# A second convolution accumulator, and the back-end interleaved with the next unit's convolution

## The edit

H becomes two buffers, chosen by the unit's parity. The two ScalarE passes that copy and square H move from the convolution to the head of the back-end. Thread B now interleaves the convolution of unit u, two steps to one, with the back-end and then the output tiles of unit u-1. The space comes from the input ring XS, which goes from 4 tiles to 3 and is loaded one tile ahead instead of two; the weights are therefore staged through fewer slots. A factor 0.5 that GpSimd applied to the loaded weights is folded into a scale (GPh), and the preamble's work of GpSimd on Wpw and Dg goes to VectorE.

```diff
-        NXS = 4
+        NXS = 3
-        H = sb("H", [128, 4, ST], F32)
+        H2 = [sb("H_%d" % i, [128, 4, ST], F32) for i in range(2)]
...
-        S.op("pool", lambda e: e.tensor_scalar(out=Win[:, :, OA:OB], in0=Win[:, :, OA:OB], scalar1=0.5, scalar2=None, op0=ALU.mult),
-             reads=["Win"], writes=["Win"])
-        stgA = XS[:, 0:4, :]
-        for kv in range(2):
-            dma(stgA[kv * 64:(kv + 1) * 64, :, :], w_out[kv * 256:(kv + 1) * 256, :].rearrange("(g d) n -> d g n", d=64),
-                [], xsn(0, 4) if kv == 0 else ["XSw"])
...
+        for gp in range(2):
+            stgA = XS[:, 0:2, :]
+            for kv in range(2):
+                dma(stgA[kv * 64:(kv + 1) * 64, :, :],
+                    w_out[kv * 256 + gp * 128:kv * 256 + (gp + 1) * 128, :].rearrange("(g d) n -> d g n", d=64),
+                    [], ALLXS if kv == 0 else ["XSw"])
...
         for hh in range(2):
-            stgC = XS[:, 2 * hh:2 * hh + 2, :]
-            nm = xsn(2 * hh, 2 * hh + 2)
+            stgC = XS[:, 0:2, :]
...
-        S.op("pool", lambda e: e.tensor_copy(out=Wpw[:], in_=stgP), reads=xsn(0, 2), writes=["Wpw"])
+        S.op("dve", lambda e: e.tensor_copy(out=Wpw[:], in_=stgP), reads=ALLXS, writes=["Wpw"])
         for j in range(4):
             for tau in range(NPE):
-                eng = "act" if (j * NPE + tau) % 2 == 0 else "pool"
+                eng = "act" if (j * NPE + tau) % 2 == 0 else "dve"
...
-                ensure_loaded(g, ahead=2)
+                ensure_loaded(g, ahead=1)
...
         def conv_gen(u):
+            H = H2[u["par"]]
+            hn = lambda j: "H%d_%d" % (u["par"], j)
...
-                S.op("act", lambda e, j=j: e.copy(out=h_of(HB, j), in_=h_of(H, j)), reads=["H%d" % j], writes=["HB%d" % j])
-                S.op("act", lambda e, j=j: e.activation(out=h_of(SQ, j), in_=h_of(H, j), func=AF.Square), reads=["H%d" % j], writes=["SQ%d" % j])
...
         def back_gen(u):
+            H = H2[par]
+            hn = lambda j: "H%d_%d" % (par, j)
+            for j in range(4):
+                S.op("act", lambda e, j=j: e.copy(out=HB[:, j, 0:T], in_=H[:, j, 0:T]), reads=[hn(j)], writes=["HB%d" % j])
+                S.op("act", lambda e, j=j: e.activation(out=SQ[:, j, 0:T], in_=H[:, j, 0:T], func=AF.Square), reads=[hn(j)], writes=["SQ%d" % j])
+            yield None
...
         def B_all():
-            pend = None
+            prev = None
             for u in units:
                 i = u["i"]
                 yield ("need", "A_done%d" % i)
-                yield from interleave(conv_gen(u), pend, n1=2)
+                yield from interleave(conv_gen(u), prev, n1=2)
                 yield ("flag", "conv_done%d" % i)
-                if pend is not None:
-                    yield ("flag", "out_done%d" % (i - 1))
-                yield from back_gen(u)
-                pend = out_gen(u)
-            yield from pend
-            yield ("flag", "out_done%d" % (len(units) - 1))
+                prev = chain(back_gen(u), out_gen(u), one(("flag", "out_done%d" % i)))
+            yield from prev
```

More of the change, by code:

```diff
@@ L233, in build_program @@
         GP = sb("GP", [128, 8], F32)
+        GPh = sb("GPh", [128, 8], F32)
         GA = sb("GA", [128, 4], F32)
@@ L271, in rsqrt_act @@
                  reads=[tmpname], writes=writes)
-        xsn = lambda lo, hi: ["XS%d" % i for i in range(lo, hi)]
+        ALLXS = ["XS0", "XS1", "XS1a", "XS1b", "XS2"]
         dma(XS[:, 0, 0:128], c_ident[:, :], [], ["XS0"])
@@ L330, in build_program @@
         HC = D_IN // 2
+        S.op("dve", lambda e: e.tensor_scalar(out=GPh[:], in0=GP[:], scalar1=0.5, scalar2=None, op0=ALU.mult), reads=["GP"], writes=["GP"])
+        xsflat = XS[:].rearrange("p a b -> p (a b)")
         for k in range(8):
             gk = GP[:, k:k + 1]
+            gkh = GPh[:, k:k + 1]
             for ch in range(2):
-                names = xsn(2 * ch, 2 * ch + 2)
-                stg = XS[:, 2 * ch:2 * ch + 2, :].rearrange("p a b -> p (a b)")[:, 0:HC]
+                names = ["XS0", "XS1a"] if ch == 0 else ["XS1b", "XS2"]
+                stg = xsflat[:, 0:HC] if ch == 0 else xsflat[:, 1536:1536 + HC]
                 c0 = ch * HC
@@ L345, in build_program @@
                          reads=rd, writes=["Win"])
-                    S.op("act", lambda e, stg=stg, k=k, gk=gk: e.activation(out=Win[:, k, OA:HC], in_=stg[:, OA:HC], func=AF.Copy, scale=gk),
+                    S.op("act", lambda e, stg=stg, k=k, gkh=gkh: e.activation(out=Win[:, k, OA:HC], in_=stg[:, OA:HC], func=AF.Copy, scale=gkh),
                          reads=rd, writes=["Win"])
                 else:
-                    S.op("act", lambda e, stg=stg, k=k, gk=gk: e.activation(out=Win[:, k, HC:OB], in_=stg[:, 0:OB - HC], func=AF.Copy, scale=gk),
+                    S.op("act", lambda e, stg=stg, k=k, gkh=gkh: e.activation(out=Win[:, k, HC:OB], in_=stg[:, 0:OB - HC], func=AF.Copy, scale=gkh),
                          reads=rd, writes=["Win"])
@@ L354, in build_program @@
                          reads=rd, writes=["Win"])
-        S.op("pool", lambda e: e.tensor_scalar(out=Win[:, :, OA:OB], in0=Win[:, :, OA:OB], scalar1=0.5, scalar2=None, op0=ALU.mult),
-             reads=["Win"], writes=["Win"])
-        stgA = XS[:, 0:4, :]
-        for kv in range(2):
-            dma(stgA[kv * 64:(kv + 1) * 64, :, :], w_out[kv * 256:(kv + 1) * 256, :].rearrange("(g d) n -> d g n", d=64),
-                [], xsn(0, 4) if kv == 0 else ["XSw"])
-        for g in range(4):
-            S.op("act", lambda e, g=g: e.activation(out=WoA[:, g, :], in_=stgA[:, g, :], func=AF.Copy, scale=GA[:, g:g + 1]),
-                 reads=xsn(0, 4) + ["XSw", "GA"], writes=["WoA", "XSw"])
+        for gp in range(2):
[4 more added lines that the diff above has]
+                    [], ALLXS if kv == 0 else ["XSw"])
+            for gl in range(2):
+                g = gp * 2 + gl
+                S.op("act", lambda e, g=g, gl=gl, stgA=stgA: e.activation(out=WoA[:, g, :], in_=stgA[:, gl, :], func=AF.Copy, scale=GA[:, g:g + 1]),
+                     reads=ALLXS + ["XSw", "GA"], writes=["WoA", "XSw"])
         for hh in range(2):
-            stgC = XS[:, 2 * hh:2 * hh + 2, :]
-            nm = xsn(2 * hh, 2 * hh + 2)
-            dma(stgC, w_out[512 + hh * 256:512 + (hh + 1) * 256, :].rearrange("(j p) n -> p j n", p=128), [], nm)
+            stgC = XS[:, 0:2, :]
+            dma(stgC, w_out[512 + hh * 256:512 + (hh + 1) * 256, :].rearrange("(j p) n -> p j n", p=128), [], ALLXS)
             for jl in range(2):
@@ L370, in build_program @@
                 S.op("dve", lambda e, j=j, jl=jl, stgC=stgC: e.tensor_scalar(out=WoC[:, j, :], in0=stgC[:, jl, :], scalar1=PV[:, j, 33:34], scalar2=None, op0=ALU.mult),
-                     reads=nm + ["PV"], writes=["WoC"])
+                     reads=ALLXS + ["PV"], writes=["WoC"])
         stgP = XS[:, 0:2, :].rearrange("p a (j n) -> p (a j) n", n=512)
-        dma(stgP, w_pw.rearrange("(j p) n -> p j n", p=128), [], xsn(0, 2))
-        S.op("pool", lambda e: e.tensor_copy(out=Wpw[:], in_=stgP), reads=xsn(0, 2), writes=["Wpw"])
+        dma(stgP, w_pw.rearrange("(j p) n -> p j n", p=128), [], ALLXS)
+        S.op("dve", lambda e: e.tensor_copy(out=Wpw[:], in_=stgP), reads=ALLXS, writes=["Wpw"])
         for j in range(4):
             for tau in range(NPE):
-                eng = "act" if (j * NPE + tau) % 2 == 0 else "pool"
+                eng = "act" if (j * NPE + tau) % 2 == 0 else "dve"
                 if eng == "act":
@@ L381, in build_program @@
                 else:
-                    S.op("pool", lambda e, j=j, tau=tau: e.tensor_scalar(out=Dg[:, j * NPE + tau, :], in0=identf[:, :], scalar1=PV[:, j, tau:tau + 1], scalar2=None, op0=ALU.mult),
+                    S.op("dve", lambda e, j=j, tau=tau: e.tensor_scalar(out=Dg[:, j * NPE + tau, :], in0=identf[:, :], scalar1=PV[:, j, tau:tau + 1], scalar2=None, op0=ALU.mult),
                          reads=["identf", "PV"], writes=["Dg"])
@@ L575, in ensure_loaded @@
                 g = ring["issued"]
-                dma(XS[:, g % NXS, :], tiles[g], [], ["XS%d" % (g % NXS)])
+                sl = g % NXS
+                dma(XS[:, sl, :], tiles[g], [], ["XS%d" % sl] + (["XS1a", "XS1b"] if sl == 1 else []))
                 ring["issued"] += 1
@@ L737, in conv_gen @@
                     out=h_of(H, j), in0=u_of(j, NPE), scalar=PV[:, j, NPE:NPE + 1], in1=c_of(j), op0=ALU.mult, op1=ALU.add),
-                    reads=["U", "PV", "pz%d" % (j % 2)], writes=["H%d" % j])
+                    reads=["U", "PV", "pz%d" % (j % 2)], writes=[hn(j)])
                 for tau in range(NPE + 1, CW):
@@ L741, in conv_gen @@
                         out=h_of(H, j), in0=u_of(j, tau), scalar=PV[:, j, tau:tau + 1], in1=h_of(H, j), op0=ALU.mult, op1=ALU.add),
-                        reads=["U", "PV", "H%d" % j], writes=["H%d" % j])
+                        reads=["U", "PV", hn(j)], writes=[hn(j)])
```

(19 more changed lines are left out.)

## What the kernel has to compute

```python
z = rms(h, g_pre) @ w_in                       # q, k, v, ga, a, b, gb
att  = sink_attention(q, k, v, meta)           # window of own and 2 chunks, 16 meta tokens
u    = a * sigmoid(b)                          # GLU
c    = depthwise_conv(left ++ u, width=31)
c    = silu(layernorm(c)) @ w_pw
y    = concat([rms(att, g_att) * silu(ga), rms(c, g_conv) * silu(gb)]) @ w_out
h    = h + rms(y, g_post)
```

## Where the time went without the edit

| what | before |
|---|---|
| median of 3 runs (lowest to highest) | 1936.21 us (1933.4 to 1936.61) |
| the profiled execution's own time | 1934.26 us |
| its span on the slowest core | 1932.7 us |
| TensorE busy | 1021.7 us (53%) |
| VectorE busy | 846.5 us (44%) |
| ScalarE busy | 694.1 us (36%) |
| GpSimd busy | 217.2 us (11%) |
| 23 convolution taps per channel block on VectorE, L740 | 574.0 us, 725 ns each |

### One profiled run, no edit

One profiled execution on the slowest core, in us unless ns is written; L12 is line 12 of the kernel. 1 busy time (PEld: TensorE's weight loads), 2 busy tenths in 40 slices (PEclk: granted clock), 3 DMA queues, 4 the chain that ended last, 5 costly groups with the idle time before them and its releaser, 6 DMA issues.

```text
span 1932.7 us, 14919 instructions; the slowest of 8 cores (1924.2 to 1932.7 us)
## 1 busy us (share of the span) xinstructions
PE 1021.7 (53%) x3941; PEld 387.9 (20%) x3941; DVE 846.5 (44%) x1212; ACT 694.1 (36%) x1327; POOL 217.2 (11%) x243
## 2 busy tenths in 40 slices
PE   0003766666745675467546754675458635642523
PEld 0001213123211321132113211221123113311211
DVE  1100018614572347336723572357335734463472
ACT  2323433434433343244324432443244423422212
POOL 0220020031003100310031003100310031002101
PEclk9999768667857775678577856785677667765766
DMA  5523001001100110012001100110001000100110
GB/s 155 163 71 100 1 1 44 0 1 55 51 26 0 49 52 11 0 56 66 33 0 45 54 33 1 36 63 33 0 33 69 11 1 15 68 12 6 38 65 33
DMA packets 23292, 74.94 MB, mean 39 GB/s; under 512 B 3522, under 2 KB 5706, under 8 KB 23208
## 3 DMA queue, kind: packets, MB, share of 16 engines
q1 hardware_dynamic: 23208, 73.98, 11.6%
HBM read 55.24 MB, written 18.98 MB: 38 GB/s over the span
## 4 chain that ended last, share of the span: by engine, by line
PE 36%; ACT 19%; DVE 19%; issue 11%; POOL 7%; DMA 6%; DVEq 1%; ACTq 0%; SPq 0%; POOLq 0%
DVE H L740 14%; PE pS L405 11%; PE pz L499 4%; PE pz L502 3%; PE pz L733 3%; POOL AM L483 2%; PE pz L782 2%; ACT TBa L386 2%; DMA XS<-w_in 2%; ACT TBb L507 2%; POOL H L772 2%; POOL ATT L481 2%; PE pO L452 2%; PE pO L455 1%; ACT Xs L389 1%
## 5 line engine op out<-in xcount | busy, mean ns | idle before, releaser
L740 DVE SCALAR_TENSOR_TENSOR H<-U,PVEC,H 128x512 f32<-128x512 bf16 (+1 forms) x792 | 574.0, 725 | 75.2 <-DVE H L740 2.8
L405 PE MATMUL pS<-XT,Win 128*128 128x512 bf16 (+2 forms) x1584 | 371.8, 393 | 140.7 <-ACT TBa L678 92.5
L405 PEld LDWEIGHTS pS<-XT,Win 128*128 128x128 bf16 x1584 | 158.7, 105 | 343.1 <-issue 210.5
L394 PE MATMUL ptr<-identb,Xs 128*128 128x128 bf16 (+1 forms) x280 | 34.3, 300 | 247.4 <-ACT Xs L389 245.0
L475 PE MATMUL pS<-AM,onesm 128*128 128x512 bf16 (+1 forms) x36 | 15.9, 597 | 184.5 <-ACT AM L471 184.5
L511 DVE TENSOR_TENSOR YS<-pz,Gpost 128x512 f32<-128x512 f32 x68 | 47.0, 691 | 151.2 <-ACT TBb L507 130.1
L462 DVE TENSOR_TENSOR ATT<-pO,RD 64x512 f32<-64x512 f32 (+1 forms) x72 | 47.4, 658 | 149.0 <-ACT RD L460 112.1
L481 POOL TENSOR_TENSOR ATT<-ATT,SGA 128x512 f32<-128x512 f32 (+1 forms) x36 | 39.6, 1099 | 585.2 <-ACT AM L471 581.0
L452 PE MATMUL pO<-P,VA 128*128 128x512 bf16 x60 | 32.7, 544 | 130.9 <-ACT P L446 98.3
L733 PE MATMUL pz<-U,Dg 128*128 128x512 bf16 (+1 forms) x288 | 93.6, 486 | 12.0 <-DVE YS L511 8.8
L499 PE MATMUL pz<-WoA,AM 128*128 128x512 bf16 x272 | 84.2, 440 | 24.9 <-POOL CM L801 12.8
(11 more groups left out here) (146 smaller groups left out, 1438.1 us busy)
## 6 DMA issues: line engine op xcount, KB each, us to landing
XS<-x_prompt SPq DMA_DIRECT2D x32, 512.0 KB, 3.7
XR<-x_prompt SPq DMA_DIRECT2D x32, 512.0 KB, 4.0
y_prompt<-XR SPq DMA_DIRECT2D x32, 512.0 KB, 2.9
XS<-w_in SPq DMA_DIRECT2D x16, 704.0 KB, 4.2
XS<-w_out SPq DMA_DIRECT2D x4, 1024.0 KB, 9.5
XS<-w_pw SPq DMA_DIRECT2D x1, 1024.0 KB, 5.4
XS<-x_sample SPq DMA_DIRECT2D x2, 512.0 KB, 3.2
XR<-x_sample SPq DMA_DIRECT2D x2, 512.0 KB, 4.4
```

Of the source, the lines that this page charges most:

```text
L394: r = e.transpose(ptr[:, k, 0:T], Xs[0:T, k * 128:(k + 1) * 128], identb[0:T, 0:T])
L405: r = e.matmul(pa[bank][:, 0:T], lhsT=Win[:, k, col0:col0 + 128], rhs=XT[:, k, 0:T], start=(k == 0), stop=(k == 7))
L740: S.op("dve", lambda e, j=j, tau=tau: e.scalar_tensor_tensor(out=h_of(H, j), in0=u_of(j, tau), scalar=PV[:, j, tau:tau + 1], in1=h_of(H, j ...
```

## Forecast, written ahead of the run

Program order, not a saturated engine, bounds a unit: 38.7 + 126.9 + 15 = 180.6 us per period, 10.4 less, over eight back-ends 83 us; 1936 - 83 gives about 1855 us, range 1780 to 1925 (8 chances in 10).

## Measured

The kernel now needs 2.7% less time.

The median falls from 1935.42 us to 1882.67 us (10 runs each); the ratio is 0.9732, with a 95% interval of 0.9720 to 0.9744. That is a gain of 52.7 us, where 81 were forecast.

What follows compares the result with a forecast made beforehand.

Steps and rivals of the forecast that it cites:

- the back-end's place in the order: Head of each convolution: back-end delays the start 29.5 us past its complete input at 822.8; moving it lets convolution start earlier.
- the side parts cancel: Preamble and input ring: w_out staging costs some 7 us, Dg scaling gives about as much back, smaller ring should not show.
- the slower staging of w_out: Preamble: the second staging of w_out is serialised, costing some 7 us more.
- the faster scaling of Dg: Preamble: alternating Dg scaling moves from GpSimd to VectorE, giving back about the 7 us that staging costs.
- the smaller ring: Input tiles: the smaller ring of inputs should not show in the time.
- 15 us of contention in thread A: Attention beside convolution, back-end and output: later issue after the gate and in-order engines coupling the chains, estimated at 15 us.
- 38.7 us from the end of one convolution to the next complete input: Head of a unit: convolution can start when U is ready, 38.7 us after the last one, up to 29.5 us earlier.
- 126.9 for thread A: Normalise, project, attend: 826.1 to 953.0 us, 126.9 us, 26 formerly under the back-end, now all beside convolution, back-end and output.
- this wait: Thread A: attention must wait for the back-end's gate and is issued later; included in the 15 us of contention.
- the case for a slower kernel: Gate holds attention, VectorE stalls on back-end statistics: contention 35 us, period 200.6, time 2013 us; slower given 0.15.
- eight periods of 10.4 us: Whole run: eight back-ends move, each period 10.4 us less, 83 us in all.
- The base period of 191.0 us: Period before the change, between convolution ends at 784.1 and 975.1 us, from which the 10.4 us gain was taken.

## Review

### Why the prediction was right in direction and too large in size

The forecast was 1855 us, in a range of 1780 to 1925; the measured time is 1882.7.

**What was right: the back-end's place in the order.** The kernel was held by the order of the program and not by a busy engine. Before the change the back-end stood in front of the next convolution, and each unit ended with VectorE alone on the last taps. After it, in mid-run, the first tap starts 2.2 us after its input is complete, and taps and attention end within 3 us of each other. This is the main cause of the gain: with everything of the change kept but the order of thread B put back, and with it the two ScalarE passes, the kernel took 1943.3 us (0.9995 to 1.0048 of the kernel before), and with the new order 1882.7. In a mid-run period of 194.3 us the stretch from the attention's square to the complete input U of the convolution fell by 10.0 us, that from there to the next normalisation by 3.0, and that between the end of attention and its square by 17.9.

**What was right: the side parts cancel.** The forecast let the slower staging of w_out and the faster scaling of Dg cancel, and the smaller ring not show. On the slowest core of each kernel the first unit's convolution ends at 389.0 us before and at 388.5 after; over the eight cores it is 383.1 to 389.9 and 374.8 to 388.5, so a gain of a few us there is not excluded. The Dg scaling did give its part back: a pair of scalings takes 0.88 us instead of 1.26, some 6 us for 16 pairs.

**The term that was too small: 15 us of contention in thread A.** The forecast added up a period as 38.7 us from the end of one convolution to the next complete input, 126.9 for thread A from first normalisation to end of attention, and 15 for contention, 180.6 in all. In a mid-run period of 187.9 us after the change the head, from end of attention to the next first normalisation, measures 32.6, and thread A 155.3, so the head was taken too long and the thread too short. Against the 130.8 of thread A in the corresponding unit before, the contention was 24.5 us, and 28.4 against the 126.9. In the account of the period it is nearly all one wait: between the attention gates and the convolution gates thread A stands for 24.1 us instead of 2.9, until the back-end of the unit two before has used the gate buffer. In that stretch the chain of waits runs for 56% through the convolution's taps and for 15% through its matmuls: the back-end's steps stand between those of the convolution, two to one, on engines that work in order, and the gate comes only when they have had their turn. The forecast had named this wait, but gave it no size of its own: it was meant to be inside the 15, and larger only in the case for a slower kernel.

**The wait itself is not a loss that can simply be taken away.** With the attention moved ahead of it the kernel took 1955.4 us: the back-end's steps were then stretched between those of the attention, and the output tiles came last. With one step of convolution to each of the back-end the wait fell to 5.8 us, and the kernel took 1984.1: 38 taps were left over at the end. Three streams share in-order engines in this phase: taps of one unit, back-end and output of the one before, attention of the one after. In the change they end within 8 us (956.8, 964.2 and 959.6 us in one period). These two shifts pulled the ends apart: the attention ended 44 us before the taps in the one, the taps 38 us after the attention in the other. A third one kept them together and was shorter: with the eight ScalarE passes at the end of the convolution, and the back-end one step shorter, the ends lay within 6 us (959.1, 957.7 and 953.1) and the kernel took 1863.7 us. On five of its eight cores the wait fell by 6.1 us and the mid-run period by 6.4, to 181.5; on the slowest core what the wait lost came back behind it. How much of the wait can be gained in all stays open.

**GpSimd beside the taps: not the cause behind the gate, open ahead of it.** The taps became slower, 752 to 806 ns on prompt units. With four more GpSimd multiplies for each unit, placed behind the gate, they went to 839 ns while the mid-run period stayed at 187.6 to 188.0 us on all eight cores. Ahead of the gate three taps of a unit fall on the back-end's multiplies, take 1.57 us instead of 0.76, and lie on the chain of waits; that is an estimate of 2.4 us for each period, which no run took away.

**The count and the base period.** The forecast counted eight periods of 10.4 us; seven gained, 7.3 us each in the mean, 51.4 in all. After the last prompt unit's taps both kernels need 176.5 us: what the sample unit gains at its start (47.0 us to its first tap, not 56.8) it loses at its end (50.3 us behind its taps, not 42.0): the output of the last prompt unit, which was ready 28.6 us before the end of these taps, is now ready 8.9 us after it, and the sample unit's own back-end stands behind that. The base period of 191.0 us was that of one short unit, which itself gained only 0.2 us (190.8 after); the mean over seven, from 389.0 to 1756.2 us, is 195.3. This error and that of the contention partly cancel, which is luck: against the true base the forecast's 180.6 would have meant 14.7 us for each period.

### What to carry to other kernels

When a block is moved out of a head and into an overlapped phase, price the phase by the chains that now have to end in it, each with the waits that the block brings: the head's saving was real, but of some 31 us saved in a period here 25.1 came back, 21.2 of them as a wait of another thread on the moved block. While one thread waits, others use the engines (here the taps), so before removing a wait ask which stream would then end last. And read a period over the whole run and on more than the slowest core, not from one unit.

### What the runs showed of the hardware

VectorE's taps read two SBUF tensors, and beside a GpSimd multiply that reads SBUF both get slower. In the chain of waits of the kernel after:

```profile
1026.04 1.57 DVE H L747
1027.70 0.76 DVE H L747
```

and in GpSimd's timeline there:

```profile
1025.41 1.64 POOL L783 TENSOR_TENSOR H<-H,R 128x512 f32<-128x512 f32 x1 [6.48 <-DVE H L781]
1031.77 1.26 POOL L783 TENSOR_TENSOR H<-H,R 128x512 f32<-128x512 f32 x1 [4.71 <-DVE H L781]
```

The tap that falls on the multiply takes 1.57 us, the next 0.76; the multiply takes 1.64 us beside taps and 1.26 where VectorE is idle. The Trainium skill, page "SBUF — State Buffer", section "Who interferes with whom", says that a VectorE instruction with two SBUF inputs contends with a GpSimd instruction that reads SBUF; the trace agrees, with 1.57 us against 0.76.

Less expected was how little the mid-run period answered to slower taps: 187.6 to 188.0 us on all cores both with the change and with 22.8 us more of tap time on prompt units. With the eight ScalarE passes moved, cores that run the same program differed: 181.5 us on the five whose mean granted clock in that period was 0.76, and 187.6 on two of the three that had 0.73 (184.2 on the third). With the change all eight had 0.75 and 187.8 to 188.0. Why the cores part was not isolated.
